# Sums of squares with one moving column of ones instead of 128

### What does this kernel compute?

```python
def rms_norm(x, g):
    xf = x.astype(jnp.float32)
    y = xf * lax.rsqrt(jnp.mean(xf * xf, axis=-1, keepdims=True) + EPS)
    return (y * g.astype(jnp.float32)).astype(x.dtype)
...
for i in range(DEPTH):
    h = rms_norm(x, norm_mix_g[i])
    x = x + (dsa_mixer if i == 0 else retention_mixer)(h, ...)
    x = x + conv_ffn(rms_norm(x, norm_ffn_g[i]), ...)
...
h = rmsnorm(x, norm_mix_w) * (1.0 + scale_m) + shift_m
x = x + gate_m * hybrid_mixer(h, ...)
h = rmsnorm(x, norm_mlp_w) * (1.0 + scale_f) + shift_f
x = x + gate_f * (jnp.square(jax.nn.relu(h @ w_up)) @ w_down)
return rmsnorm(x, norm_final_w)
```

### Which lines change?

In each place where squares are summed, the moving operand is one column of ones instead of 128, and the sums of the two blocks of 128 tokens go to two adjacent columns of the PSUM bank instead of two areas of 128 columns that hold 128 copies each. In the retention heads these are columns 400 and 401 of bank 7, in the others columns 0 and 1 of the bank used before. The reader on VectorE takes the two adjacent columns instead of columns 0 and 128. Order, semaphores and the number of matmuls stay.

```diff
--- before.py
+++ after.py
@@ -206,15 +206,11 @@
                     mm.then_inc(down_done, 1)
             mm.then_inc(w_used, 1)
 
-        def token_sums(bank):
-
-            return ps[:, bank, 0:SEQ].rearrange("p (b t) -> p b t", b=NB)[:, :, 0]
-
         def sum_squares(pe, v, k):
 
             pe.wait_ge(sq_ready, NT * v + k + 1)
             for b in range(NB):
-                mm = pe.matmul(ps[:, sum_bank(v), b * P:(b + 1) * P], sq[:, k, b * P:(b + 1) * P], ones,
+                mm = pe.matmul(ps[:, sum_bank(v), b:b + 1], sq[:, k, b * P:(b + 1) * P], ones[:, 0:1],
                                start=(k == 0 and b == 0), stop=(k == NT - 1), skip_group_check=True)
             if k == NT - 1:
                 mm.then_inc(sum_ready, 1)
@@ -267,7 +263,7 @@
         def vec_inv(dve, step, v, eps):
 
             dve.wait_ge(sum_ready, v + 1)
-            dve.tensor_scalar(rs_var[:, 0:NB], token_sums(sum_bank(v)), 1.0 / DM, eps, ALU.mult, ALU.add).then_inc(var_ready, 1)
+            dve.tensor_scalar(rs_var[:, 0:NB], ps[:, sum_bank(v), 0:NB], 1.0 / DM, eps, ALU.mult, ALU.add).then_inc(var_ready, 1)
             rsqrt(dve, step, RS[v], NB, inv_tok[:, :])
             step(dve.tensor_scalar(diag[:, 0], ident, inv_tok[:, 0:1], None, ALU.mult))
             dve.tensor_scalar(diag[:, 1], ident, inv_tok[:, 1:2], None, ALU.mult).then_inc(diag_ready, 1)
@@ -432,7 +428,7 @@
             def x_sums(i):
                 pe.wait_ge(sq_ready, i + 1)
                 for b in range(NB):
-                    mm = pe.matmul(ps[:, 7, b * P:(b + 1) * P], sq[:, 2 * X_PAIRS[i // 2] + i % 2, b * P:(b + 1) * P], ones,
+                    mm = pe.matmul(ps[:, 7, b:b + 1], sq[:, 2 * X_PAIRS[i // 2] + i % 2, b * P:(b + 1) * P], ones[:, 0:1],
                                    start=(i == 0 and b == 0), stop=(i == NT - 1), skip_group_check=True)
                 if i == NT - 1:
                     mm.then_inc(sum_ready, 1)
@@ -709,7 +705,7 @@
             split_lo(dve, 4)
             split_lo(dve, 5)
             dve.wait_ge(sum_ready, 1)
-            dve.tensor_scalar(rs_var[:, 0:NB], token_sums(7), 1.0 / DM, EPS_A, ALU.mult, ALU.add).then_inc(var_ready, 1)
+            dve.tensor_scalar(rs_var[:, 0:NB], ps[:, 7, 0:NB], 1.0 / DM, EPS_A, ALU.mult, ALU.add).then_inc(var_ready, 1)
             rsqrt(dve, step, RS[0], NB, inv_tok[:, :])
             for o, scale in ((inv_lat, 1.0 / LAT), (inv_idx, 1.0 / IDX_DIM), (inv_w, float((HEADS_A * IDX_DIM) ** -0.5))):
                 ins = dve.scalar_tensor_tensor(out=o, in0=inv_tok[:, :], scalar=scale, in1=inv_tok[:, :], op0=ALU.mult, op1=ALU.mult)
@@ -1066,7 +1062,7 @@
                 pe.wait_ge(ret_sq, per_head(2, 2, h, it))
                 for b in range(NB):
                     for e in range(4):
-                        mm = pe.matmul(ps[:, 7, b * P:(b + 1) * P], sq[:, e, b * P:(b + 1) * P], ones, start=(e == 0), stop=(e == 3))
+                        mm = pe.matmul(ps[:, 7, 400 + b:401 + b], sq[:, e, b * P:(b + 1) * P], ones[:, 0:1], start=(e == 0), stop=(e == 3))
                 mm.then_inc(ret_sum, 1)
 
             def head(h, it=None):
@@ -1180,7 +1176,7 @@
                                           ALU.mult).then_inc(decayed_ready, 1)
                     if j == 10:
                         dve.wait_ge(ret_sum, per_head(1, 1, h, it))
-                        dve.tensor_scalar(rs_var[:, 0:NB], token_sums(7), 1.0 / 512, EPS_A, ALU.mult, ALU.add).then_inc(var_ready, 1)
+                        dve.tensor_scalar(rs_var[:, 0:NB], ps[:, 7, 400:402], 1.0 / 512, EPS_A, ALU.mult, ALU.add).then_inc(var_ready, 1)
                         rsqrt(dve, step, RS_RET + h, NB, rs_root[:, 0:NB], it)
                         step(dve.tensor_scalar(diag[:, 2], ident, rs_root[:, 0:1], None, ALU.mult))
                         dve.tensor_scalar(diag[:, 3], ident, rs_root[:, 1:2], None, ALU.mult).then_inc(ret_diag, 1)
@@ -1328,7 +1324,7 @@
                 pe.wait_ge(ysq_ready, in_group(1, 1, g, it))
                 for b in range(NB):
                     for t in range(4):
-                        mm = pe.matmul(ps[:, 5, b * P:(b + 1) * P], sq[:, t, b * P:(b + 1) * P], ones, start=(t == 0), stop=(t == 3))
+                        mm = pe.matmul(ps[:, 5, b:b + 1], sq[:, t, b * P:(b + 1) * P], ones[:, 0:1], start=(t == 0), stop=(t == 3))
                 mm.then_inc(ysum_ready, 1)
 
             def tail_spread(g, it):
@@ -1595,7 +1591,7 @@
                     dve.tensor_tensor(z_s, cv[:, 2:6], z_s, ALU.mult).then_inc(yz_ready, 1)
                 if j == 2:
                     dve.wait_ge(ysum_ready, in_group(1, 1, g, it))
-                    dve.tensor_scalar(rs_var[:, 0:NB], token_sums(5), 1.0 / 512, EPS_B, ALU.mult, ALU.add).then_inc(var_ready, 1)
+                    dve.tensor_scalar(rs_var[:, 0:NB], ps[:, 5, 0:NB], 1.0 / 512, EPS_B, ALU.mult, ALU.add).then_inc(var_ready, 1)
                 if j == 3:
                     rsqrt(dve, step, RS_SSD + g, NB, root_s, it)
                     step(dve.tensor_scalar(diag[:, 2], ident, root_s[:, 0:1], None, ALU.mult))
```

### What does the profiler show before the change?

The page is one execution under the profiler, slowest core; times in us unless marked ns, Lnnn a source line. Parts: engine busy times, 40 slices in busy tenths (PEclk is TensorE's granted clock), DMA queues, the critical chain, the costliest instruction groups (busy, mean ns, idle before and its releaser), DMA issues.

```text
span 1310.3 us, 27212 instructions
## 1 busy us (share of the span) xinstructions
PE 1251.7 (96%) x9950; PEld 1214.5 (93%) x9950; DVE 954.2 (73%) x1727; ACT 700.5 (53%) x1088; POOL 28.8 (2%) x58
## 2 busy tenths in 40 slices
PE   8988999999999999999999899889899998999997
PEld 7978999999999999999999789889899997999997
DVE  5765788888787787788888797887785555555554
ACT  5555555557345545555555656666655345544442
POOL 0000000000000000000000000000000000000000
PEclk9989999999999999999999899999999998999999
DMA  8334566665655676566655354444445543555550
GB/s 301 114 99 143 161 215 195 209 230 178 243 192 214 231 274 213 191 207 208 221 186 189 110 177 161 161 144 159 128 146 177 192 163 110 177 181 181 183 160 32
DMA packets 71567, 234.66 MB, mean 179 GB/s; under 512 B 7232, under 2 KB 15680, under 8 KB 70864
## 3 DMA queue, kind: packets, MB, share of 16 engines
q1 hardware_dynamic: 63696, 203.86, 47.0%
q0 software_dynamic: 7664, 29.92, 6.9%
q10 hardware_dynamic: 144, 0.02, 0.0%
HBM read 232.69 MB, written 1.08 MB: 178 GB/s over the span
## 4 chain that ended last, share of the span: by engine, by line
PE 51%; DVE 29%; issue 9%; ACT 8%; DVEq 1%; DMA 0%; ACTq 0%; SPq 0%; PEldq 0%
PE ps L182 15%; PE ps L183 14%; PE ps L184 14%; DVE w_lo L174 12%; DVE arena L940 3%; DVE arena L934 3%; ACT w_hi L169 2%; DVE arena L942 2%; ACT arena L883 2%; DVE arena L1641 1%; PE ps L217 1%; DVE b_lo L963 1%; DVE arena L361 1%; PE ps L1381 1%; DVE arena L959 1%
## 5 line engine op out<-in xcount | busy, mean ns | idle before, releaser
L182 PE MATMUL ps<-a_hi,w_hi 128*128 128x256 f32 x1912 | 556.1, 291 | 10.3 <-DVE a_lo L1250 5.3
L174 DVE TENSOR_TENSOR w_lo<-w_raw,w_hi 128x1024 fp32r<-128x1024 f32 x381 | 462.2, 1220 | 115.3 <-ACT w_hi L169 112.9
L183 PE MATMUL ps<-a_lo,w_hi 128*128 128x256 f32 x1912 | 545.0, 285 | 0.0
L184 PE MATMUL ps<-a_hi,w_lo 128*128 128x256 f32 x1912 | 544.6, 285 | 0.0
L169 ACT ACTIVATE w_hi<-w_raw 128x1024 fp32r<-128x1024 f32 x381 | 387.1, 1046 | 8.5 <-PE ps L184 6.5
L182 PEld LDWEIGHTS ps<-a_hi,w_hi 128*128 128x128 f32 x1912 | 370.3, 194 | 22.6 <-issue 13.9
L183 PEld LDWEIGHTS ps<-a_lo,w_hi 128*128 128x128 f32 x1912 | 371.1, 194 | 0.5 <-issue 0.2
L184 PEld LDWEIGHTS ps<-a_hi,w_lo 128*128 128x128 f32 x1912 | 370.8, 194 | 0.0
L182 PE MATMUL ps<-b_hi,w_hi 128*128 128x256 f32 x928 | 265.4, 286 | 10.2 <-DVE b_lo L963 4.4
L183 PE MATMUL ps<-b_lo,w_hi 128*128 128x256 f32 x928 | 262.6, 283 | 0.0
L184 PE MATMUL ps<-b_hi,w_lo 128*128 128x256 f32 x928 | 262.6, 283 | 0.0
(11 more groups left out here) (259 smaller groups left out, 1169.3 us busy)
## 6 DMA issues: line engine op xcount, KB each, us to landing
w_raw<-stream SPq DMA_DIRECT2D x381, 512.0 KB, 4.3
arena<-ada POOLq DMA_DIRECT2D x48, 512.0 KB, 5.5
c_hi<-cum_rows POOLq DMA_DIRECT2D x4, 1024.0 KB, 5.6
con<-consts SPq DMA_DIRECT2D x1, 1440.0 KB, 10.8
arena<-x SPq DMA_DIRECT2D x2, 512.0 KB, 4.4
out<-arena SPq DMA_DIRECT2D x2, 512.0 KB, 3.0
arena<-c_rows POOLq DMA_DIRECT2D x1, 512.0 KB, 6.7
par<-params SPq DMA_DIRECT2D x1, 301.0 KB, 12.1
```

Source lines behind the costliest of these rows:

```text
L174: dve.tensor_tensor(w_lo[:, s % RING], w_raw[:, s % RING], w_hi[:, s % RING].bitcast(F32), ALU.subtract).then_inc(w_lo_ready, 1)
L182: pe.matmul(o, wh, xh, start=start, stop=False, skip_group_check=shared)
L183: pe.matmul(o, wh, xl, start=False, stop=False, skip_group_check=shared)
L184: return pe.matmul(o, wl, xh, start=False, stop=stop, skip_group_check=shared)
```

### What were the times without the change?

| | |
|---|---|
| median of 3 runs | 1314.17 us (1312.35 to 1315.13) |
| profiled execution: its time, its span | 1312.35 us, 1310.3 us |
| TensorE matmul busy | 1251.7 us (96%) |
| TensorE weight load busy | 1214.5 us (93%) |
| VectorE busy | 954.2 us (73%) |
| ScalarE busy | 700.5 us (53%) |
| mean granted TensorE clock | 0.984 |
| chain that ended last | PE 51%, DVE 29%, issue 9%, ACT 8% |

### What happened to the run time?

The kernel now needs 0.78% more time.

With the change the kernel takes 1323.17 us (median of 4 runs, 1321.47 to 1326.67) against 1313.26 us (4 runs, 1312.33 to 1315.13), a ratio of 1.0078 with a 95% interval of 1.0052 to 1.0102: less than 1% slower, but clear of the noise. The profiled execution has a span of 1323.8 us, 13.5 us more than the one of before, and a mean granted clock of 0.966 against 0.984.

The account below looks back on a forecast made before the run. TensorE was taken to set the pace, its matmuls and weight loads unchanged; 1314.2 us less 0.7 for some six block ends 0.11 us earlier gave 1313.5 us, range 1311.3 to 1319.

Parts of the forecast that it names:

- the narrow matmul costs TensorE as much as the wide one: Four records to the second product behind: 0.56 us with 128 columns, 0.57 with one; the weight load sets the pace.
- a block of sums ends 0.11 us earlier: Block of four lasts 0.50 us in place of 0.61; some six exposed ends, 0.7 us saved in all.
- the reader of two adjacent columns is no cheaper or dearer: On VectorE, reads of two strided numbers and of two adjacent ones should cost the same.
- the sums cost the same: At all sums: 176 calls keep their matmuls and weight loads, so the narrow form comes no faster; total 1313.5 us, same 0.63.
- strongest way to slower: Sums ahead of the first feed-forward: one-column burst, then wait, lowers the clock; one fall gives about 1318.5 us; slower 0.24.
- the burst ahead of the first feed-forward: Sums of that norm, 3.7 us of one-column matmuls keeping the array nearly empty, followed by the wait for the spread.
- a fair sample of the new form: Four one-column records at 54.68 us, second product behind at 55.25, compared with 128 columns at 22.37 us: 0.57 against 0.56.
- The price of a fall: Behind the norm ahead of the first feed-forward: some 32 matmuls at the slow pace take 8 us instead of 3.4.

### Why was the prediction wrong?

The main cause: with one moving column in place of 128 the sums take TensorE as long but hand it far fewer columns, and in and behind the norms its granted clock falls from 2.4 to 1.2 GHz in places where it did not fall before; products there start 0.21 us apart in place of 0.12. The kernel took 1323.17 us against 1313.26; the mean granted clock was 0.965 to 0.973 in every execution with the change and 0.979 to 0.984 in every one of the kernel before. With the 128 columns put back in the seven norms alone the kernel took 1313.85 us, with 64 columns everywhere 1314.65 us, and with the one-column sums kept but enough wide matmuls put between them in the first three norms the clock stayed at 1.00 there. What inside TensorE lowers the clock no trace shows.

What was right:

- That the narrow matmul costs TensorE as much as the wide one. From the first of four records to the second product behind them it is 0.56 us with 128 columns and 0.56 with one; a burst of 32 takes 3.74 us with 128 and 3.71 with 64. The pace, some 0.11 us for each record, doesn't depend on the moving columns; what is left to set it is the weight load. The Trainium skill, "TensorE: Matmul & The Clock Gate", section "LDWEIGHTS (loading the stationary operand)", has a weight load take its number of columns over 1.2 in ns, which is 107 ns for 128. At the full clock the trace's pace agrees: the records of the second norm's burst start 112 ns apart, though the single load is recorded with 192 ns, as loads overlap. At the lower clock it does not: the last records of that burst start 213 ns apart with the change.
- That a block of sums ends 0.11 us earlier: 0.50 us in place of 0.61. It bought no time: VectorE's wait of 0.9 us in the four retention heads went away, but no start there moved, and its wait for the norms' sums went from 15.3 to 16.3 us, as the second norm's burst itself took 4.89 us in place of 3.74 when the clock fell in it.
- That the reader of two adjacent columns is no cheaper or dearer: with the old columns and reader, and one moving column, the kernel took 1322.78 us, as with the change within the spread.

What was wrong is the step from "the sums cost the same" to "the time stays the same", 1313.5 us. It held TensorE's speed fixed, and the products around the sums did not keep their pace: 24 matmuls in place of 37 at 22 to 26 us, at a granted clock of 0.57 in place of 1.00. The prediction did name such a fall, as its strongest way to slower, but failed in two respects:

- It saw one place in danger, the burst ahead of the first feed-forward, and priced it as one fall, 1318.5 us. The trace after shows falls in or behind all of the first four norms, and in all four state-space groups. The first norm, whose sums stand among products (four records, then three products, eight times), falls at 22 to 30 us although PE is busy for 4.00 of 4.00 us; the prediction had looked for danger only where a burst was followed by a wait. And the place that it named, the second norm, is the least certain one: three kernels with 64 or 128 columns there fell behind it too (one column only in the heads and groups: 0.63 at 130 to 134 us; 64 columns everywhere: 0.58; one column only in the first norm: 0.72 at 138 to 144 us), where the trace of the kernel before has no fall. What remains for the change there is that its fall, from 128 to 139 us, was longer than in those three.
- It took the 32 one-column records that the kernel has had all along, in the attention's query slabs, as a fair sample of the new form. They are, for the pace. For the clock they are not: it was 1.00 among them, from 54 to 72 us. The first sixteen stand there four at a time beside a whole slab's 24 products, in the first norm's slab four beside three. That this density makes the difference fits the kernel with matmuls put between the sums, but the slabs themselves were not tried.

The price of a fall was overrated in the other direction. The prediction took some 4.6 us for one (8 in place of 3.4 us for 32 matmuls), from a row of the kernel before with 7 matmuls in 2 us at the lower clock; by that row 32 take 9.1 us, not 8. And the row holds more than the clock: TensorE also waited there for VectorE's low parts before every third product.

```profile
745.41 0.41 PE L184 MATMUL ps<-a_hi,w_lo 128*128 128x256 f32 x1
...
745.75 0.29 PEld L182 LDWEIGHTS ps<-a_hi,w_hi 128*128 128x128 f32 x1 [0.23 <-DVE a_lo L1250]
```

By the starts alone, 0.21 us apart in place of 0.12, an estimate for 32 products is 2.9 us. In the traces a fall in the third norm moved the starts by 1.5 us, and the longest, in and behind the second norm, by 3.6 us, of which 1.9 were taken back by 137 us, where TensorE had to wait before anyhow. With one column in the first norm alone the kernel took 3.0 us longer by the ratio (1.2 to 4.9), 1.0 in the median. So several shorter falls make up the 9.9 us between the medians, and no single one.

One part stays open. In the trace of the whole change 4.25 of the 13.5 us arise in the state-space groups, some 1.4 us at each of three falls. The kernel with one column only in heads and groups lost 1.6 us at each of two such falls, and yet ends at 1.0001 of the time before (0.9989 to 1.0014). The trace of before had a fall of its own in those parts (0.83 at 874 to 880 us) that this kernel's trace doesn't show. That the falls of both kinds cancel there is read from one execution of each and was not tried further; nor was any of the norms behind the first narrowed alone.

On the clock: the Trainium skill, "TensorE: Matmul & The Clock Gate", section "Part 1: The HAM clock gate", says that "the default state is throttled, and activity releases the throttle". This case's rows agree in that 0.50 and 1.00 are the two levels, and that 1.00 returns while products run on (30 to 34 us with the change, 32 matmuls). The busy share of the profile does not tell the two apart here: it is 4.00 of 4.00 us at 22 to 26 us with 128 columns and with one, and the clock is 1.00 in the first and 0.57 in the second.

### What carries over to other kernels?

Cutting the moving columns of a matmul whose pace does not depend on them brought only the end of each block forward, here by 0.11 us, and it cost the granted clock where such matmuls stood thick in time. Look at the granted clock in the windows around each of them before expecting "no change". A TensorE that the profile calls fully busy can still fall to 1.2 GHz; count matmuls in a window beside its busy time, 24 against 37 here. A form that the kernel already uses elsewhere is evidence for its own pace, but was none here for the clock, as it stood among more products there.

### What was unexpected of the hardware?

- The clock fell to 0.50 with matmul after matmul in flight and no idle time beside it (22 to 26 us, 4.00 of 4.00 us busy, 0.57), in three kernels with one-column sums everywhere and in the one with them in the first norm alone, and neither with 64 or 128 columns there nor with two wide matmuls behind each pair of sums.
- 64 columns in place of 128 left the time (1.0012) and, but for a fall behind the second norm that 128 columns can show too, the places of the falls nearly as they were, while one wide matmul of 512 columns behind each pair of one-column sums was not enough to keep the clock up, and four (two in the first norm) were.
- At the lower clock weight loads got longer too: a load of squares took up to 337 ns, 192 in the median, and one-column records started 213 ns apart in place of 112.
